# Activations of a hybrid decoder layer stored by chunks of columns: thirds of 387 instead of 345, 345 and 471

## The chip, the cores and the metric

The kernel runs on all 8 cores of one Trainium2 chip (two dies, cores 0 to 3 and 4 to 7). Each core runs the same program on its own inputs; nothing is sent between cores. The metric is the device time of the slowest core in microseconds, and a comparison rests on the median of several executions. Engines are named as in the profile: PE (TensorE), DVE (VectorE), ACT (ScalarE), POOL (GpSimd) and SP (SyncE, which here only issues DMAs).

## What is computed

One layer of a decoder with three groups of heads that share one input projection, for 4 prompts of 2048 tokens and 128 samples of 8 tokens, with 2048 features:

```
proj = x @ w_in                       # 2048 -> 6672 columns, split into the parts below
u = glu_a * sigmoid(glu_b);  hc = causal_dwconv(u, width 31);  layer norm;  silu(hc) * silu(conv_gate)
q, k, v = silu(causal_dwconv(qkv, width 4));  q, k normalised
S_t = a_t S_{t-1} + k_t u_t^T,  u_t = beta_t (v_t - a_t S_{t-1}^T k_t),  o_t = S_t^T q_t     # 8 heads of 128
o = rmsnorm(o) * silu(dn_gate);  mem = softmax(mq @ mem_k) @ mem_v * silu(mem_gate)          # 4 heads of 128
y = layer_norm(alpha * x + [conv | delta | mem] @ w_out)
```

The outputs are y and the new states: last rows of both convolutions, the delta state S, and keys and values of the memory.

## The kernel before, in words

A core takes one half of a prompt (1024 tokens) and 16 samples (128 tokens): 1152 own tokens. Since the delta rule is a recurrence over the whole prompt, each core also runs keys and values of the first half (the prefix, zeros on the cores of the first half). Activations stand feature-major in SBUF, as bf16, 16 blocks of 128 features: `xP`, 1027 columns of the prefix (3 rows of halo in front), and `xO`, 1182 columns of own tokens (30 rows of halo, 1024 prompt and 128 sample columns). They come from HBM as float32 and are cast by DMAs on POOL's queue: three for `xP` (L1279), two for `xO` (L1283), between them and around them the blocks of weights (`load_w`, L210, 128 columns of w_in each, a ring of four buffers). In both tensors a feature block k is a row of 1027 or 1182 columns, so what a DMA brings for one partition is written in 16 runs.

The first phase (block at L545 to about L1405) is an order written out by hand: `for b in range(-2, 18): for j in range(24)`, 24 slots a band, and every engine walks the same slots in its own list, with semaphores between them. A head index n is projected in band b = n - 2: n from 0 to 7 are the prefix (weights k and v), 8 to 15 own tokens (k, v, q and gate), 16 the conv gates, 17 the memory's keys and values. Each weight is applied in three chunks of columns j = 0, 1, 2 (L713, 16 matmuls each, one for each block of features). `chunk_cols` gives the columns: with 3 columns of halo 345, 345 and 343 for the prefix, 345, 345 and 471 for own tokens (the third holds the samples), and 384 three times for gates. `P_MM` spreads the matmuls evenly by their number over the 24 slots (4 a slot for n < 8, 8 a slot after). A chunk goes to PSUM bank `ci % 2`; the matmuls of chunk ci wait for the copy by ACT (`s_tap`) and the taps by DVE (`s_cv`) of chunk ci - 2.

Each q/k/v chunk then takes this way: ACT scales the bank by the last tap of the width-4 convolution (L927, for third chunks of own tokens after four small copies, L922 to L926), DVE adds three taps (L1196), ACT applies SiLU (L961), POOL squares (L1355). `CH3` holds the chunks' shares, 342, 342 and 340. In the same slots run: the steps of the WY form of head n = b + 1 (`a_step`), the recurrence of two heads in two lanes (`hop`, three slots for a tile of 128 tokens: L660/L662, L675/L676, L681/L685 on PE, with L1098, L932, L1107, L943 on DVE and ACT between them), and, from slot 62 on, the width-31 convolution: projections (L731, `CONV_CH`, 394 columns three times), and 31 taps on DVE (L1248).

The decays of the tokens are computed at slots 10 to 18 for the prefix and 50 to 58 for own tokens (`decays`, L620 reads all columns), transposed and stored as `trs` [64, 6, 128] and, for the samples, `trsS` [8, 3, 128], a buffer of its own. SP copies them into `rows` with many small DMAs: 24 at L558, 24 at L575, 3 for `trsS` at L581. PE needs the first three of them for step "D" of n = 0 (L764), and the last three for n = 16. SP walks its own list in order: before L581 it waits for the conv inputs of the last channel block and issues their output (L564, L565); after it come the loads of `sqkv` (L586), for which ACT waits at L922.

The outputs of the recurrence go through `osb`, one buffer [128, 2, 128] f32 for each lane, which ACT writes at L938; PE's L681 waits for it (`s_ts`).

The second phase (L1407 on) is the memory attention, the sample recurrence and the output projection. It reads `xO` in three chunks of 384 columns (`proj_fm`, L228) and uses the memory of `xO` as scratch afterwards (`xf`).

Of the kernel before, what the change touches and what calls it, by code (L numbers as in the profile page):

```python
# [53 lines left out]
def build_nc():  # L54
# [9 lines left out]
    xp_d = din("xp", [3, 128, 16, 345])  # L64
    xo_d = din("xo", [2, 128, 16, 591])
# [88 lines left out]
    with ExitStack() as es:  # L154
# [20 lines left out]
        xP = region[:, 0:16 * NP].rearrange("p (k n) -> p k n", k=16)  # L175
# [3 lines left out]
        xO = sb(es2, [128, 16, NO], BF)  # L179
# [45 lines left out]
        def proj_fm(e, bank, w, c0, n, key):  # L225

            for k in range(16):
                ins = e.matmul(out=psb[bank][:, 0:n], lhsT=wt(w)[:, k, :], rhs=xO[:, k, c0:c0 + n], start=k == 0, stop=k == 15)  # L228
            ins.then_inc(s_pj, 1)
# [39 lines left out]
        sgt = late[:, 0:788].bitcast(F32)  # L269
# [12 lines left out]
        accs = sb(dl2, [128, 684])  # L282
        acc = [accs[:, 342 * i:342 * i + 342] for i in range(2)]
# [15 lines left out]
        trsS = sb(dl2, [8, 3, 128], BF)  # L299
# [13 lines left out]
        usamp = region[:, 16 * NP:16 * NP + 1216].bitcast(F32).rearrange("p (s l) -> p s l", l=38)  # L313
# [231 lines left out]
        with nc.Block() as block:  # L545
# [63 lines left out]
            def _(e):  # L609
                def decays(f, i):  # L610
                    bx, by = psb[D_BANK[f][0]], psb[D_BANK[f][1]]
                    tiles = range(NT)[TILES[f]]
                    if i == 0:
                        e.wait_ge(s_wbd, 16)
                        for j in (0, 1, 2) if f == 0 else (3, 4):
                            e.wait_ge(s_x[j], 16)
                        for q, t in enumerate(tiles):
                            for k in range(16):
                                xt = xP[:, k, 3 + 128 * t:131 + 128 * t] if t < 8 else xO[:, k, O_OWN + 128 * (t - 8):O_OWN + 128 * (t - 7)]
                                ins = e.matmul(out=bx[:, 16 * q:16 * q + 16], lhsT=xt, rhs=wbd[:, k, :], start=k == 0, stop=k == 15)  # L620
# [28 lines left out]
                for b in range(-2, 18):  # L649
                    for j in range(24):  # L650
# [66 lines left out]
                        for c, jj, x, k0, k1 in C_MM.get(slot(b, j), []):  # L717
                            p, (c0, w) = 3 * c + jj, CONV_CH[jj]
                            if k0 == 0:
                                wait_w(e, ("C", c, x))  # L720
                                if p == 0:

                                    e.wait_ge(s_stA, 2)
                                    e.wait_ge(s_gp, 2)
                                    e.wait_ge(s_trs, 2)
                                if p and x:
                                    e.wait_ge(s_glu, p)
                                if not x:
                                    e.wait_ge(s_sg, 2 * p + 1)
                            for k in range(k0, k1 + 1):  # L730
                                ins = e.matmul(out=psb[4][:, 0:w], lhsT=wt(("C", c, x))[:, k, :], rhs=xO[:, k, c0:c0 + w], start=k == 0, stop=k == 15)  # L731
                            if k1 == 15:
                                ins.then_inc(s_cpj, 1)
# [126 lines left out]
            def _(e):  # L860
# [3 lines left out]
                def decays(f, i):  # L864
# [19 lines left out]
                    else:  # L884
                        e.wait_ge(s_gt, f + 1)
                        ins = e.copy(out=trs[:, 3 * f:3 * f + 3, :], in_=v3(by.bitcast(BF)[0:64, 0:384]))
                        if f == 1:
                            ins = e.copy(out=trsS[:], in_=v3(by.bitcast(BF)[0:8, 384:768]))
                        ins.then_inc(s_trs, 1)

                for b in range(-2, 18):
                    for j in range(24):

                        for c in P_END.get(prev(b, j, 1), []):
# [20 lines left out]
                            if c in OWNS:  # L915
# [10 lines left out]
                                e.copy(out=ost[h % 2][:, kind_of(c), 48:51], in_=bk[:, 340:343]).then_inc(s_pre, 1)  # L926
# [18 lines left out]
                        for c in P_END.get(prev(b, j, 3), []):  # L945
# [15 lines left out]
                            e.activation(out=dst[:, 342 * jj:342 * jj + w], in_=acc[CONVN[c] % 2][:, 0:w], func=AF.Silu).then_inc(s_sil, 1)  # L961
# [61 lines left out]
            def _(e):  # L1023
# [59 lines left out]
                for b in range(-2, 18):  # L1083
                    for j in range(24):
# [134 lines left out]
                        if slot(b, j) in C_GLU:  # L1219
# [54 lines left out]
            def _(e):  # L1274
# [123 lines left out]
        with ExitStack() as ph:  # L1398
# [43 lines left out]
            xf = xO[:].rearrange("p k n -> p (k n)").bitcast(F32)  # L1442
# [59 lines left out]
            with nc.Block() as block:  # L1502
# [65 lines left out]
                def _(e):  # L1568
# [8 lines left out]
                    for g in range(NSLOT):  # L1577
# [56 lines left out]
                        if key:  # L1634
# [5 lines left out]
                            proj_fm(e, PJ[key] % 2, w, O_OWN + MEM_CH[jj][0], 384, key)  # L1640
# [537 lines left out]
```

## Time and profile before

| | us |
|---|---|
| median of three runs (lowest) | 1343.38 (1340.74) |
| profiled execution, whole | 1348.57 |
| its span on the slowest core (core 7) | 1347.0 |
| spans of the 8 cores | 1329.0 to 1347.0 |
| PE busy (share of span) | 1074.6 (80%) |
| DVE busy | 845.4 (63%) |
| ACT busy | 600.8 (45%) |
| POOL busy | 591.6 (44%) |

The span is the time from the first to the last instruction of a core; the row above it has the launch around it. Busy shares are means over stages of different kinds; below, stretches are looked at one by one. The profile gives matmul ends by a model, so starts, and the time between starts, are the safer numbers. A DMA's time to landing runs from its issue to the last of its 16 completions, one for each DMA engine. "GB/s" counts bytes as written, bf16 where a DMA casts, and KB in the DMA view are 1024 bytes of the same kind.

### The profile page before, as it was taken

To read this page: it belongs to the slowest core of one execution; us is meant where nothing else is said; L and a number is where in the kernel's file an instruction comes from. 1 tells how busy PE (TensorE), PEld (TensorE's weight loads), DVE (VectorE), ACT (ScalarE), POOL (GpSimd) and SP (SyncE) were. 2 spreads that over 40 slices of the span, in tenths; PEclk is the share of its full clock that TensorE was granted. 3 is DMA by queue.
4 is the path that set the end of the run, shared out by engine and by line. 5 is a ranking of instruction groups with operands and counts; after the bars stand their busy time and mean duration, and the time that the engine had idled before them with its cause. 6 is when DMAs were issued, how large, how long until landed. Compare 5 with 4: busy or idle time off the path is not lost. (4 is left out here: it accounts for less than half of the span.)

```text
span 1347.0 us, 33114 instructions; the slowest of 8 cores (1329.0 to 1347.0 us)
## 1 busy us (share of the span) xinstructions
PE 1074.6 (80%) x11252; PEld 640.2 (48%) x11252; DVE 845.4 (63%) x1593; ACT 600.8 (45%) x1420; POOL 591.6 (44%) x629
## 2 busy tenths in 40 slices
PE   1677996797779788978788899999866788499994
PEld 0445553454446455645455555555643445244442
DVE  0244448967975898486788867664541464457777
ACT  0343553453435344444455555655442455323333
POOL 2032147865882966278342423424311001346653
PEclk9787898798789899999899999999987899699998
DMA  9991131032114112422132221422465848967772
GB/s 139 156 139 18 18 65 17 18 49 42 18 24 67 33 33 40 67 42 37 33 55 38 41 49 33 84 52 34 80 115 93 144 88 156 195 203 231 242 227 115
DMA packets 56067, 112.18 MB, mean 83 GB/s; under 512 B 21072, under 2 KB 35792, under 8 KB 53072
## 3 DMA queue, kind: packets, MB, share of 16 engines
q0 software_dynamic: 23712, 66.79, 30.6%
q1 hardware_dynamic: 32192, 43.28, 10.9%
q8 instruction: 95, 1.56, 0.5%
q14 instruction: 68, 0.56, 0.1%
HBM read 156.38 MB, written 21.07 MB: 132 GB/s over the span
## 5 line engine op out<-in xcount | busy, mean ns | idle before, releaser
L713 PE MATMUL ps<-t 128*128 128x345 bf16 (+3 forms) x2496 | 496.8, 343 | 59.2 <-DMA t<-xp 35.3
L713 PEld LDWEIGHTS ps<-t 128*128 128x128 bf16 x2496 | 233.8, 103 | 204.2 <-issue 68.6
L1196 DVE SCALAR_TENSOR_TENSOR t<-ps,t 128x342 f32<-128x342 f32 (+1 forms) x360 | 204.8, 569 | 97.2 <-ACT t L927 81.2
L1248 DVE SCALAR_TENSOR_TENSOR t<-t 128x1024 f32<-128x1024 f32 x120 | 166.5, 1388 | 5.0
L210 POOL DMA_DIRECT2D t<-w_blk x76 | 45.1, 593 | 258.2 <-PE ps L713 154.9
L1660 PE MATMUL ps<-t 128*128 128x512 bf16 x576 | 133.4, 387 | 3.7 <-DVE t L1845 3.7
L1355 POOL TENSOR_TENSOR t<-t 128x342 bf16<-128x342 bf16 (+1 forms) x72 | 58.9, 819 | 157.1 <-ACT t L961 140.2
L1375 POOL TENSOR_SCALAR t<-t 128x128 f32<-128x128 f32 x120 | 109.3, 911 | 12.6 <-POOL t L1377 10.3
L1176 DVE TENSOR_TENSOR t<-ps,t 128x512 bf16<-128x512 f32 x85 | 58.7, 690 | 75.7 <-PE ps L829 73.9
L927 ACT ACTIVATE t<-ps,t 128x342 f32<-128x342 f32 (+1 forms) x120 | 66.1, 551 | 86.5 <-PE ps L713 86.0
L943 ACT CAST t<-t 128x128 bf16<-128x128 f32 x128 | 38.6, 301 | 142.5 <-DVE t L1107 115.9
L1377 POOL TENSOR_TENSOR t<-t 128x128 f32<-128x128 f32 x120 | 82.8, 690 | 18.1 <-POOL t L1375 0.4
L1660 PEld LDWEIGHTS ps<-t 128*128 128x128 bf16 x576 | 54.6, 99 | 70.3 <-issue 9.5
L961 ACT ACTIVATE t<-t 128x342 bf16<-128x342 f32 (+1 forms) x120 | 59.0, 491 | 59.7 <-DVE t L1196 59.3
L660 PE MATMUL ps<-t 128*128 128x128 bf16 x120 | 27.8, 232 | 69.4 <-ACT t L943 69.1
L731 PE MATMUL ps<-t 128*128 128x394 bf16 x384 | 78.7, 338 | 2.2 <-DVE t L1229 2.2
L228 PE MATMUL ps<-t 128*128 128x384 bf16 x384 | 70.5, 339 | 5.4 <-PEq L545 5.4
L1107 DVE SCALAR_TENSOR_TENSOR t<-t,ps 128x128 f32<-128x128 f32 x120 | 40.9, 340 | 43.6 <-PE ps L685 28.2
L1080 DVE TENSOR_TENSOR t<-ps,t 128x1024 bf16<-128x1024 bf16 x34 | 41.4, 1217 | 35.2 <-PE ps L782 18.4
L1389 POOL TENSOR_TENSOR t<-t 128x2 f32<-128x2 f32 x32 | 22.3, 701 | 77.0 <-DVE t L1256 77.0
L228 PEld LDWEIGHTS ps<-t 128*128 128x128 bf16 x384 | 38.6, 102 | 36.4 <-issue 14.7
L1338 POOL TENSOR_TENSOR t<-t 64x512 bf16<-64x512 bf16 x34 | 44.4, 1307 | 24.5 <-DVE t L1153 21.2
(254 smaller groups left out, 2042.6 us busy)
## 6 DMA issues: line engine op xcount, KB each, us to landing
t<-w_blk POOLq DMA_DIRECT2D x76, 512.0 KB, 5.5
t<-xres SPq DMA_DIRECT2D x18, 512.0 KB, 5.3
t<-sdelta SPq DMA_DIRECT2D x16, 512.0 KB, 6.5
odelta_s<-t SPq DMA_DIRECT2D x16, 512.0 KB, 4.0
y<-t SPq DMA_DIRECT2D x8, 1024.0 KB, 4.7
t<-w_out POOLq DMA_DIRECT2D x3, 2048.0 KB, 27.8
t<-xo POOLq DMA_DIRECT2D x2, 2364.0 KB, 68.4
t<-ck POOLq DMA_DIRECT2D x4, 1024.0 KB, 9.2
```

Source lines behind the costliest of these rows:

```text
L228: ins = e.matmul(out=psb[bank][:, 0:n], lhsT=wt(w)[:, k, :], rhs=xO[:, k, c0:c0 + n], start=k == 0, stop=k == 15)
L713: ins = e.matmul(out=psb[ci % 2][:, 0:n_], lhsT=wt(w)[:, k, :], rhs=m[:, k, c0:c0 + n_], start=k == 0, stop=k == 15)
L731: ins = e.matmul(out=psb[4][:, 0:w], lhsT=wt(("C", c, x))[:, k, :], rhs=xO[:, k, c0:c0 + w], start=k == 0, stop=k == 15)
L927: e.activation(out=acc[CONVN[c] % 2][:, 0:w], in_=bk[:, 3:3 + w], func=AF.Copy, scale=pv[:, PV_QW + 4 * fc + 3:PV_QW + 4 * fc + 4]).then_i ...
L961: e.activation(out=dst[:, 342 * jj:342 * jj + w], in_=acc[CONVN[c] % 2][:, 0:w], func=AF.Silu).then_inc(s_sil, 1)
L1176: e.tensor_tensor(out=Yn[:].rearrange("p t n -> p (t n)"), in0=psb[7], in1=Yb[(k - 1) % 2][:].rearrange("p t n -> p (t n)"), op=ALU.add).t ...
L1196: ins = e.scalar_tensor_tensor(out=av[:, 0:w], in0=bk[:, q:q + w], scalar=pv[:, PV_QW + 4 * fc + q:PV_QW + 4 * fc + q + 1], in1=av[:, 0:w] ...
L1248: o.inc(e.scalar_tensor_tensor(out=hv, in0=src, scalar=cw, in1=hv, op0=ALU.mult, op1=ALU.add))
L1355: e.tensor_tensor(out=dst[:, a0:a0 + w], in0=q[:, a0:a0 + w], in1=q[:, a0:a0 + w], op=ALU.mult).then_inc(s_sqr, 1)
L1375: o.inc(e.tensor_scalar(out=utap[:], in0=usamp[:, :, q:q + 8], scalar1=cw, scalar2=None, op0=ALU.mult))
L1377: ins = e.tensor_tensor(out=hs, in0=hs, in1=utap[:], op=ALU.add)
L1660: ins = e.matmul(out=psb[OB[u]][:], lhsT=mixT[:, k, 128 * ti:128 * ti + 128], rhs=wo[k // 4][:, k % 4, 512 * nb:512 * nb + 512], start=k = ...
```

## The change

1. `xP` and `xO` become lists of three tensors, one for each chunk, each with its own halo of 3 columns (30 for the first of `xO`), so that the columns on a border are stored twice: 387, 387 and 259 columns for the prefix, 414, 387 and 387 for own tokens. The host lays out the inputs in the same way (`xp0` to `xp2`, `xo0` to `xo2`), and each partition's share of a chunk is one run at both ends of the DMA. There are three DMAs for `xO` instead of two.
2. All chunks follow: `CH3` 384, 384, 256; `CONV_CH` 414, 384, 384. Own q/k/v chunks have 387 columns each.
3. `accs` grows from 684 to 768 columns. To make room `trsS` is placed in the first output buffer `osb[0]`, and ACT waits before its first write there until all 27 later copies into `rows` have landed.

The diff, cut:

```diff
-CH3 = [(0, 342), (342, 342), (684, 340)]
-CONV_CH = [(0, 394), (394, 394), (788, 394)]
+XP_W, XO_W, XO_OWN = [387, 387, 259], [414, 387, 387], [30, 3, 3]
+CH3 = [(0, 384), (384, 384), (768, 256)]
+CONV_CH = [(0, 414), (414, 384), (798, 384)]
...
-        xP = region[:, 0:16 * NP].rearrange("p (k n) -> p k n", k=16)
+        xP = [region[:, 16 * 387 * j:16 * (387 * j + XP_W[j])].rearrange("p (k n) -> p k n", k=16) for j in range(3)]
...
-        xO = sb(es2, [128, 16, NO], BF)
+        xall = sb(es2, [128, 16 * sum(XO_W)], BF)
+        xO = [xall[:, 16 * sum(XO_W[:j]):16 * sum(XO_W[:j + 1])].rearrange("p (k n) -> p k n", k=16) for j in range(3)]
...
-        accs = sb(dl2, [128, 684])
+        accs = sb(dl2, [128, 768])
...
-        trsS = sb(dl2, [8, 3, 128], BF)
+        trsS = osb[0][0:8, :, :].rearrange("p x n -> p (x n)")[:, 0:192].bitcast(BF).rearrange("p (r n) -> p r n", n=128)
...
             if n < 8:
-                return xP, 342 * j, [345, 345, 343][j]
+                return xP[j], 0, XP_W[j]
             if x < 3 and n < 16:
-                return xO, O_Q0 + 342 * j, [345, 345, 471][j]
-            return xO, O_OWN + 384 * j, 384
+                return xO[j], XO_OWN[j] - 3, 387
+            return xO[j], XO_OWN[j], 384
...
                         for j in (0, 1, 2) if f == 0 else (3, 4):
-                            e.wait_ge(s_x[j], 16)
+                            e.wait_ge(s_x[j], 32 if j == 4 else 16)
...
-                                sv = bk[:, 343:471].rearrange("p (s l) -> p s l", l=8)
+                                sv = bk[:, 259:387].rearrange("p (s l) -> p s l", l=8)
...
                         if r == 1 and n >= 8:
                             L, h = n % 2, n % 8
+                            if not L and ot_no(n, t) == 1:
+                                e.wait_ge(s_rows2, 16 * 27)
...
-                for i, (c0, c1) in enumerate(((0, 345), (345, 687), (687, NP))):
-                    e.dma_start(out=xP[:, :, c0:c1], in_=xp_d[i][:, :, 0:c1 - c0]).then_inc(s_x[i], 16)
+                for i in range(3):
+                    e.dma_start(out=xP[i], in_=xp_d[i]).then_inc(s_x[i], 16)
                 for w in (("P", 0, 1), ("P", 1, 0), ("P", 1, 1)):
                     load_w(e, w)
-                for i in range(2):
-                    e.dma_start(out=xO[:, :, 591 * i:591 * i + 591], in_=xo_d[i]).then_inc(s_x[3 + i], 16)
+                for i in range(3):
+                    e.dma_start(out=xO[i], in_=xo_d[i]).then_inc(s_x[min(3 + i, 4)], 16)
```

No engine's instructions change their order; their shapes do, and two places differ. On POOL, at the program's start, the DMAs stood so before (t are SBUF tensors, the sizes partitions x blocks x columns):

```order
L1276 DMA t<-w_bd 128x256
L210 DMA t<-w_blk 128x2048
L1279 DMA t<-xp 128x16x345
L1279 DMA t<-xp 128x16x342
L1279 DMA t<-xp 128x16x340
L210 DMA t<-w_blk 128x2048 x3
L1283 DMA t<-xo 128x16x591 x2
```

and now so:

```order
L1281 DMA t<-w_bd 128x256
L211 DMA t<-w_blk 128x2048
L1284 DMA t<-xp 128x6192 x2
L1284 DMA t<-xp 128x4144
L211 DMA t<-w_blk 128x2048 x3
L1288 DMA t<-xo 128x6624
L1288 DMA t<-xo 128x6192 x2
```

Each chunk of x is one long run for a partition, and the queue has one DMA more. On ACT, in band b = 8, slots 1 to 5, where the first output of a recurrence is copied to `osb` (L938 before, L943 now), the list was

```order
L977 ACTIVATE t<-ps 128x1024 [waits s_aPE,s_aPOOL,s_aDVE]
L932 ACTIVATE t<-ps,t 128x128 [waits s_bum0]
L938 ACTIVATE t<-ps,t 128x128
L927 ACTIVATE t<-ps,t 128x342 [waits s_pj,s_psil]
L932 ACTIVATE t<-ps,t 128x128 [waits s_bum1]
L961 ACTIVATE t<-t 128x342 [waits s_pcv,s_bkq0]
```

and is

```order
L982 ACTIVATE t<-ps 128x1024 [waits s_aPE,s_aPOOL,s_aDVE]
L935 ACTIVATE t<-ps,t 128x128 [waits s_bum0]
L943 ACTIVATE t<-ps,t 128x128 [waits s_rows2]
L930 ACTIVATE t<-ps,t 128x384 [waits s_pj,s_psil]
L935 ACTIVATE t<-ps,t 128x128 [waits s_bum1]
L966 ACTIVATE t<-t 128x384 [waits s_pcv,s_bkq0]
```

The copy to `osb` now waits for SP's small DMAs, and everything behind it on ACT's list stands behind that wait.

## Rows read from the trace of the kernel before

**Rows 1.** Timeline of PE, 22 to 48 us (start, us, what, idle before).
```profile
23.58 4.69 PE L713 MATMUL ps<-t 128*128 128x345 bf16 x16 [23.58 <-DMA t<-xp]
34.45 4.38 PE L713 MATMUL ps<-t 128*128 128x345 bf16 x16 [6.19 <-DMA t<-xp]
44.40 3.60 PE L713 MATMUL ps<-t 128*128 128x343 bf16 x12 [5.57 <-DMA t<-xp]
```

**Rows 2.** DMA issues (KB each, median us to landing) and POOL's issue of xp.
```profile
t<-xp POOLq DMA_DIRECT2D x1, 1380.0 KB, 20.5
t<-xp POOLq DMA_DIRECT2D x1, 1368.0 KB, 30.2
t<-xp POOLq DMA_DIRECT2D x1, 1360.0 KB, 38.8
...
t<-w_blk POOLq DMA_DIRECT2D x76, 512.0 KB, 5.5
...
2.84 3.45 POOL L1279 DMA_DIRECT2D t<-xp  x3
```

**Rows 3.** Weight blocks issued at 2 to 3 us and at 6 to 8 us.
```profile
L210 POOL DMA_DIRECT2D t<-w_blk x1: 556/556/556, 2.3 to 2.3; - x1
...
DMA to landing us min/median/max: 10.4/10.4/10.4
...
L210 POOL DMA_DIRECT2D t<-w_blk x3: 536/541/552, 6.3 to 7.4; - x3
...
DMA to landing us min/median/max: 41.0/43.6/45.9
```

**Rows 4.** Timeline of PE, 566 to 582 us.
```profile
567.95 1.35 PE L713 MATMUL ps<-t 128*128 128x345 bf16 x8
...
571.66 0.22 PE L681 MATMUL ps<-t 128*128 128x128 bf16 x1
...
571.77 1.76 PE L713 MATMUL ps<-t 128*128 128x471 bf16 x8
...
576.74 1.34 PE L713 MATMUL ps<-t 128*128 128x345 bf16 x8 [1.05 <-DVE t L1196]
```

**Rows 5.** Windows: stretch, busy PE, PEld, DVE, ACT, POOL, clock, DMA share, GB/s.
```profile
13.00:37.00 24.00, 7.24 (x25) 3.58 (x26) 1.72 (x3) 2.32 (x3) 0.75 (x1) 0.88 1.14 146
44.00:48.00 4.00, 3.60 (x18) 2.02 (x19) 0.00 (x0) 0.00 (x0) 0.00 (x0) 0.50 1.01 165
...
1053.00:1064.00 11.00, 7.58 (x36) 4.30 (x35) 5.51 (x11) 6.98 (x17) 0.59 (x1) 0.92 0.96 175
```

**Rows 6.** Timelines of SP and PE: the first small copies into rows.
```profile
67.31 16.92 SPq L558 DMA_DIRECT2D t<-t  x24
...
75.00 0.38 PE L764 MATMUL ps<-t 128*128 128x512 bf16 x1 [3.55 <-DMA t<-t]
```

**Rows 7.** Windows, 430 to 860 us.
```profile
430.00:860.00 430.00, 370.76 (x4074) 227.54 (x4071) 329.39 (x654) 217.44 (x603) 219.36 (x258) 0.96 0.27 46
```

**Rows 8.** Waits of PE, 430 to 860 us (us in total, times, longest).
```profile
PE ps L713 <- DVE t L1196: 15.7, 19, 1.4
```

**Rows 9.** Groups by form, 112 to 960 us, DVE (busy us, mean ns, idle before).
```profile
L1196 DVE SCALAR_TENSOR_TENSOR t<-ps,t 128x342 f32<-128x342 f32 x216 | 122.8, 569 | 19.4 <-ACT t L927 9.5 <-DVE t L1196 0.5
...
L1213 DVE SCALAR_TENSOR_TENSOR t<-t 128x128 f32<-128x128 f32 x72 | 25.7, 357 | 7.9 <-DVE t L1213 0.5
```

**Rows 10.** Timeline of SP, 560 to 577 us.
```profile
567.44 0.62 SPq L565 DMA_DIRECT2D oconv_new<-t  x1
568.16 5.37 SPq L581 DMA_DIRECT2D t<-t  x3
...
574.17 0.43 SPq L586 DMA_DIRECT2D t<-sqkv  x1
```

**Rows 11.** Timeline of ACT, 566 to 582 us.
```profile
570.33 0.37 ACT L938 ACTIVATE t<-ps,t 128x128 f32<-128x128 f32 x1
...
577.96 0.24 ACT L922 COPY t<-t 128x48 f32<-128x48 f32 x1 [2.80 <-DMA t<-sqkv]
```

More of the change, by code:

```diff
@@ L61, in dout @@
         return nc.dram_tensor(name, list(shape), dt, kind="ExternalOutput").ap()
-    xp_d = din("xp", [3, 128, 16, 345])
-    xo_d = din("xo", [2, 128, 16, 591])
+    xp_d = [din("xp%d" % j, [128, 16, XP_W[j]]) for j in range(3)]
+    xo_d = [din("xo%d" % j, [128, 16, XO_W[j]]) for j in range(3)]
     xres = din("xres", [NM, 2048])
@@ L223, in wt, with proj_fm @@
             return wsl[W_SLOT[w][0]]
-        def proj_fm(e, bank, w, c0, n, key):
+        def proj_fm(e, bank, w, j, n, key):
             for k in range(16):
-                ins = e.matmul(out=psb[bank][:, 0:n], lhsT=wt(w)[:, k, :], rhs=xO[:, k, c0:c0 + n], start=k == 0, stop=k == 15)
+                ins = e.matmul(out=psb[bank][:, 0:n], lhsT=wt(w)[:, k, :], rhs=xO[j][:, k, XO_OWN[j]:XO_OWN[j] + n], start=k == 0, stop=k == 15)
             ins.then_inc(s_pj, 1)
@@ L268, in build_nc @@
         aqS = [aq[0][:, 4:8, :], sb(dl2, [128, 4, 128], BF)[:], late[:, 512:1024].rearrange("p (t n) -> p t n", n=128)]
-        sgt = late[:, 0:788].bitcast(F32)
+        sgt = late[:, 0:828].bitcast(F32)
         vTs = sb(dl2, [128, 8, 128], BF)
@@ L281, in build_nc @@
         vT = [sb(dl2, [128, 1024], BF) for _ in range(2)]
-        accs = sb(dl2, [128, 684])
-        acc = [accs[:, 342 * i:342 * i + 342] for i in range(2)]
+        accs = sb(dl2, [128, 768])
+        acc = [accs[:, 384 * i:384 * i + 384] for i in range(2)]
         kvst = [accs[:, 256 * i:256 * i + 256] for i in range(2)]
@@ L310, in build_nc @@
         X1T = sb(dl2, [64, 8, 64], BF)
-        usamp = region[:, 16 * NP:16 * NP + 1216].bitcast(F32).rearrange("p (s l) -> p s l", l=38)
+        usamp = region[:, 16 * sum(XP_W):16 * sum(XP_W) + 1216].bitcast(F32).rearrange("p (s l) -> p s l", l=38)
         s_sg, s_glu, s_ctap, s_up, s_un, s_chist = (sem("s_c" + x) for x in ("sg", "glu", "tap", "up", "un", "hist"))
@@ L615, in decays @@
                         for j in (0, 1, 2) if f == 0 else (3, 4):
-                            e.wait_ge(s_x[j], 16)
+                            e.wait_ge(s_x[j], 32 if j == 4 else 16)
                         for q, t in enumerate(tiles):
                             for k in range(16):
-                                xt = xP[:, k, 3 + 128 * t:131 + 128 * t] if t < 8 else xO[:, k, O_OWN + 128 * (t - 8):O_OWN + 128 * (t - 7)]
+                                xc, c0 = (xP[t // 3], 3) if t < 8 else (xO[(t - 8) // 3], XO_OWN[(t - 8) // 3])
+                                c0 += 128 * (t % 3 if t < 8 else (t - 8) % 3)
+                                xt = xc[:, k, c0:c0 + 128]
                                 ins = e.matmul(out=bx[:, 16 * q:16 * q + 16], lhsT=xt, rhs=wbd[:, k, :], start=k == 0, stop=k == 15)
@@ L730, in _ @@
                             for k in range(k0, k1 + 1):
-                                ins = e.matmul(out=psb[4][:, 0:w], lhsT=wt(("C", c, x))[:, k, :], rhs=xO[:, k, c0:c0 + w], start=k == 0, stop=k == 15)
+                                ins = e.matmul(out=psb[4][:, 0:w], lhsT=wt(("C", c, x))[:, k, :], rhs=xO[jj][:, k, XO_OWN[jj] - (30 if jj == 0 else 0):XO_OWN[jj] - (30 if jj == 0 else 0) + w], start=k == 0, stop=k == 15)
                             if k1 == 15:
@@ L887, in decays @@
                         if f == 1:
-                            ins = e.copy(out=trsS[:], in_=v3(by.bitcast(BF)[0:8, 384:768]))
+                            ins = e.copy(out=trsS, in_=v3(by.bitcast(BF)[0:8, 384:768]))
                         ins.then_inc(s_trs, 1)
@@ L1440, in build_nc @@
             stb = [at(ar, 78464 + 32 * i, [8]) for i in range(3)]
-            xf = xO[:].rearrange("p k n -> p (k n)").bitcast(F32)
+            xf = xall[:].bitcast(F32)
             Ss = [at(ar, 60416, [16, 128]), at(xf, 0, [16, 128])]
@@ L2128 @@
             xo[0:30] = x_prompt[b, 994:1024]
-        xpt = np.zeros((3, 128, 16, 345), np.float32)
-        for i, (c0, c1) in enumerate(((0, 345), (345, 687), (687, NP))):
-            xpt[i, :, :, 0:c1 - c0] = xp[c0:c1].reshape(c1 - c0, 16, 128).transpose(2, 1, 0)
+        part = lambda a, c0, n: C(a[c0:c0 + n].reshape(n, 16, 128).transpose(2, 1, 0))
         sl = slice(16 * c, 16 * c + 16)
         in_maps.append({
-            "xp": xpt, "xo": C(xo.reshape(2, 591, 16, 128).transpose(0, 3, 2, 1)), "xres": own,
+            "xp0": part(xp, 0, 387), "xp1": part(xp, 384, 387), "xp2": part(xp, 768, 259),
+            "xo0": part(xo, 0, 414), "xo1": part(xo, 411, 387), "xo2": part(xo, 795, 387), "xres": own,
             "mt": C(mem_prompt[b].reshape(256, 16, 128).transpose(2, 1, 0)),
```

13 lines of the change are left out of this document (6 added, 7 removed).

## The prediction

> **What bounds the kernel now.** I read the chip from its start to its end. First the timeline of PE over the first 48 us [rows 1]: PE starts its three first chunks of columns at 23.58, 34.45 and 44.40 us, and each time what ended its idle time (23.58, 6.19 and 5.57 us, 35.3 us together) is the landing of a piece of xp. Nothing else can run ahead of these chunks, so the first 44 us are set by the DMA queue. Then the DMA view [rows 2]: what stands in the queue ahead of the last piece of xp, and when each piece is there. After 112 us the DMA share is small; the stretch 430 to 860 us [rows 7] has PE busy for 370.8 of 430 us and DVE for 329.4. There each engine runs its own list in order, and a wait on one slot's result is passed round: what is left of idle time on PE is short, as its 19 waits for DVE's taps, 15.7 us in all [rows 8]. From 1023 us on comes the second phase, which the change touches only by names and by three equal chunks.
>
> **The change part by part.** Columns are conserved: 345+345+343 = 1033 = 387+387+259, and 345+345+471 = 1161 = 3 x 387, and 3 x 394 = 414+384+384. Eight matmuls of 471 columns took 1.76 us and eight of 345 took 1.35 us [rows 4]: 51 ns each for 126 columns, 0.41 ns a column at full clock. The number of matmuls is unchanged, so PE's sum is unchanged: 0. The same holds for the taps on DVE: 569 ns for 342 columns and 357 ns for 128 [rows 9] make 1.0 ns a column, 613 ns for 384 and 483 ns for 256, and per weight 3 x (613+613+483) against 3 x 3 x 569: within 0.01 us. Zero as a sum; what the new shares do to the waits comes below.
>
> Loading x. A partition's share of a chunk was 16 runs of 345 (342, 340) columns in bf16, 690 bytes each; it becomes one run of 6192 or 4144 columns, 12,384 or 8,288 bytes. How fast do they land? The weight block ahead of xp is issued at 2.30 us and lands 10.4 us later, at 12.75; xp's pieces, issued from 2.84 us on and 1.15 us apart, land at 23.3, 34.2 and 44.0 us (20.5, 30.2 and 38.8 us after their issues) [rows 2, 3]. That is 4108 KB in 31.2 us, 132 KB/us. The three weight blocks behind them, whose runs are 2048 columns (4,096 bytes), land 43.6 and 45.9 us after issues at 6.8 and 7.4 us, the last at 53.3: 3 x 512 KB in 9.3 us, 165 KB/us. The mean rate over all engines says it less strongly: 146 GB/s while only xp moves and 165 GB/s while only weight blocks do [rows 5]. The landing counts the slowest of the 16 engines, and that is what PE waits for, so I take the landings. At 165 KB/us the new 4132 KB need 25.0 us in place of 31.2: the pieces land at 22.1, 31.5 and 37.7 us, and the last is 6.2 us earlier. The first is a little earlier though it is 12% larger. Bounds: by the mean rates 31.2 x (1 - 146/165) = 3.6 us; by the 175 GB/s of the output weights, whose runs are 16 KB [rows 5], 7.2 us; by rate unchanged, a loss of 0.2 us. I take 6.2 as the new runs are at least as long as those of the weight blocks.
>
> The Trainium skill ("DMA: Bandwidth & Descriptors", Specifications) has a rule against this: a transfer reaches line rate from 512 bytes up, and 690 is over that. By it the front of the kernel would gain nothing and the sum would be some 5 us higher. The measured landings disagree with it in this kernel, and I leave it a chance below.
>
> What follows x in the queue. SP copies 24 small rows from 67.31 us on, 16.92 us of issuing, and PE at 75.00 us waits 3.55 us for the first three of them [rows 6]. They cross xo, which is still landing. A run of 12.1 KB on one of 16 engines takes 12.1 x 16 / 165 = 1.2 us. If each of three small copies stands behind one more such run, that is 3.6 us; if they pass as before, 0. Both are bounds; I take 1.0, since the issue on SP and not the transport sets most of those 7.7 us. Front of the kernel: -6.2 + 1.0 = -5.2 us. POOL's issues get shorter (1.15 us each for xp now, 0.56 for a weight block [rows 2, 3]) and there is one more; POOL has nothing to do until 33 us, so that costs nothing.
>
> The new wait. The rows of the samples (trsS) now lie in the first output buffer of lane 0, so ACT's first write there (L938, at 570.33 us, [rows 11]) must wait for the three copies that read them. SP issues these right after the two conv outputs, and on this core the first issue was held up, so that the three took 568.16 + 5.37 = 573.53 us [rows 10]. With a good 1 us to land that is 574.7, 4.4 us after ACT is ready. Behind L938 on ACT stand the tap of the next chunk, the next copy of u, and a SiLU; PE's L681 at 571.66 us needs L938 and PE is held until about 575.1, 3.4 us [rows 4]. Some of it comes back: ACT then stands idle for 2.80 us before 577.96 us because of a load of sqkv that SP issues at 574.2 us [rows 10, 11], and that load isn't delayed by ACT. PE has idle time of its own there too (1.05 us at 576.74 [rows 4]). I take 2.7 us of 4.4; bounds 1 and 4.4.
>
> New shares in the bands with own columns (430 to 860 us). PE's first two chunks of each weight get 42 columns longer, 16 x 42 x 0.41 ns = 0.28 us each, the third 0.55 us shorter. The bank of a chunk is asked for again two chunks later. So the third chunk's slow end (ACT has four more copies there) gets 0.28 us more cover, and the second chunk's bank is asked for 0.55 us sooner. One helps and one hurts; between -8 (half of the 15.7 us gone) and +7 (below) I take +0.5.
>
> Sum against the profiled execution, span 1347.0 and 1348.6 us in all: -5.2 + 2.7 + 0.5 = -2.0, 1346.6 us. That execution lies 5.2 us above the median of the runs shown, so the forecast for the median is **1341 us**, which no measurement of this kernel can tell from no change.
>
> **The rivals.** (a) Run length doesn't matter above 512 bytes: xp lands at 44.1 us, the sum is +3.4 and the time 1347 us. For it speaks the small difference of mean rates [rows 5], against it the landings. Chance 0.12. (b) Balance pays: own columns in equal thirds let PE run at an even pace, half of the 15.7 us of waits for taps and as much of what they cause goes: 8 us less, 1333 us. For it speaks that the wait sits on one engine which is busy 86% of the stretch [rows 7, 8]; against it, that PE is already held by work elsewhere, as ACT. Chance 0.13. (c) The other side: the bank wait at the first chunk of a weight, as the 1.05 us at 576.74 us [rows 4], grows. The second chunk ends 0.55 us later and its taps take 3 x 44 ns more, so the bank comes free 0.7 us later in the band, while the work in between has shrunk; in 8 bands 5.6 us, and with 0.4 us at some 4 third chunks +7: 1348 us. It decides, and the kernel ends slower than before, when these waits grow by over 2.5 us in all, 0.3 us a band. For it: the same wait comes again and again [rows 8]; against: DVE and ACT may be the ones that are late there, and then PE's later end is covered. Chance 0.15. (d) The forecast: 0.60, on its own 1335 to 1348.
>
> **How the numbers follow.** 1341 is the likeliest. The range reaches over (b) and (c) and the bounds of x's landing and of ACT's wait: 1333 to 1351. More than 2% either way would need 27 us. x can give 7.2 at the most, balance 8 more. Faster 0.02, within 0.95, slower 0.03.
>
> **What would show it.** In the profile after: chunks of PE at about 22, 32 and 38 us rather than 23.6, 34.5 and 44.4 (by (a) 24, 36 and 44); a mean rate of 165 GB/s or more over 13 to 37 us; PE's wait for the small copies between 3.5 and 7 us; a wait of ACT of 2 to 5 us before its first write to the output buffer, near 565 us; PE's waits for taps between 430 and 860 us near 16 us (8 by (b), over 20 by (c)); and matmuls of 387 columns at 162 ns apart. What would make me wrong: a wait that moves from the landing of x to something later in the first 112 us, or a band that is longer by more than 1 us.

## The result and the profile after

| | before | after |
|---|---|---|
| median of all executions, us | 1342.36 | 1353.02 |
| lowest, us | 1339.71 | 1348.9 |
| ratio, 95% interval | | 1.0078, 1.0059 to 1.0097 |
| span of a core, mean of 8 cores and of the executions compared | 1335.1 | 1344.6 |
| mean granted clock over the same | 0.9095 | 0.9060 |

The changed kernel is slower by 10.5 us (0.0078 x 1342.36). That is under 2%, but the interval is well clear of no change, the sign is the other one, and 1353 lies outside the range given. The last two rows are means over every core of every execution compared (of before, 19 that stood beside the first experiments): the whole chip is slower, not one unlucky core. In some executions the cores of one die run at a lower granted clock and take some per cent longer; ratios, intervals and means of cores leave these out here and below, medians in us do not.

The page of the profile after, its lines on the span and the engines:

```profile
span 1347.4 us, 33116 instructions; the slowest of 8 cores (1339.7 to 1347.4 us)
...
PE 1080.7 (80%) x11252; PEld 641.3 (48%) x11252; DVE 846.8 (63%) x1593; ACT 599.2 (44%) x1420; POOL 586.3 (44%) x630
```

The shares are those of before, within a point. The profiled execution of after is the fastest of its eight runs (1348.9 us), that of before lies 5 us above its median, so the two spans (1347.0 and 1347.4) hide the difference. What follows therefore compares places in the program, on the same core or as a mean of all eight.

**The start.** Timeline of PE, core 7 of after (start, us, what, idle before), against [rows 1, 6]:

```profile
23.18 5.19 PE L716 MATMUL ps<-t 128*128 128x387 bf16 x16 [23.18 <-DMA t<-xp]
...
32.00 4.23 PE L716 MATMUL ps<-t 128*128 128x387 bf16 x16 [3.63 <-DMA t<-xp]
...
38.88 2.76 PE L716 MATMUL ps<-t 128*128 128x259 bf16 x12 [2.65 <-DMA t<-xp]
...
73.77 0.58 PE L767 MATMUL ps<-t 128*128 128x512 bf16 x1 [8.53 <-DMA t<-t]
```

The third chunk starts 5.5 us sooner (38.88 for 44.40), but PE then stands 8.53 us before the small copies, where it stood 3.55, and is only 1.2 us ahead at 73.77. As means of all cores: PE's wait for the small copies is 7.3 us (2.7 before), the last piece of xp lands at 38.0 us (42.2 before), the first small copy is issued at 59.7 (65.6), and PE's matmul behind it starts at 71.7 (73.0). Of 5.9 us won, PE keeps 1.3. The window 13 to 37 us (columns as in [rows 5]) shows the rate forecast, and fuller engines:

```profile
13.00:37.00 24.00, 9.42 (x32) 4.19 (x32) 1.85 (x3) 2.96 (x4) 0.82 (x1) 0.93 0.99 165
```

**The bands.** I took the start of PE's first small product of each band (128x1, L746 before and L749 after), which stands in every kernel, and averaged over the cores, after minus before: -5.9 us in band -1, -3.2 in the next (the small copies), -2.3 in band 6, -0.8 in band 8, +1.3 at the start of band 12, +4.3 and +6.8 at the next two. Bands 12 and 13 lose 2.9 and 2.5 us, and so on every core within 0.1 us. Those two bands on core 7, before and after (columns as in [rows 5], the clock third from the end). Before:

```profile
801.40:853.20 51.80, 47.98 (x574) 30.04 (x572) 36.26 (x90) 31.42 (x95) 17.86 (x22) 1.00 0.26 45
853.20:905.50 52.30, 48.05 (x571) 29.99 (x570) 36.33 (x90) 31.38 (x96) 18.28 (x21) 1.00 0.35 65
```

After:

```profile
798.10:852.80 54.70, 49.56 (x571) 30.94 (x570) 36.35 (x90) 31.22 (x95) 17.90 (x21) 0.97 0.25 43
852.80:907.60 54.80, 49.80 (x572) 31.05 (x570) 36.49 (x90) 31.21 (x95) 18.24 (x21) 0.97 0.34 62
```

DVE, ACT and POOL are busy to within 0.2 us as before; the work is the same. In band 12 PE is busy 1.6 us longer and idle 1.3 us longer, and its clock is no longer full. Where this happens, in PE's timeline of before:

```profile
825.22 0.69 PE L807 MATMUL ps<-t 64*64 64x64 bf16 x32
...
825.97 1.34 PE L713 MATMUL ps<-t 128*128 128x345 bf16 x8
828.98 0.44 PE L816 MATMUL ps<-t 64*64 64x64 bf16 x16 [1.67 <-ACT t L987]
```

and of after:

```profile
822.10 0.69 PE L810 MATMUL ps<-t 64*64 64x64 bf16 x32
...
822.86 1.48 PE L716 MATMUL ps<-t 128*128 128x387 bf16 x8
826.65 0.55 PE L819 MATMUL ps<-t 64*64 64x64 bf16 x16 [2.31 <-ACT t L992]
...
828.17 2.49 PE L716 MATMUL ps<-t 128*128 128x387 bf16 x8
830.60 0.44 PE L819 MATMUL ps<-t 64*64 64x64 bf16 x16
```

L819 (L816) is step L1 of the WY form, which needs ACT's copy of the bank that the step before it (L0: L807, L810) filled. PE waits 2.31 us for it in place of 1.67, and behind the longer wait it works at half clock for 3.4 us: eight matmuls of 387 columns, 1.31 us at full clock, fill the 2.43 us from 828.17 to 830.60. ACT, before and then after (band starts at 801.43 and 798.10 us):

```profile
821.43 0.55 ACT L927 ACTIVATE t<-ps,t 128x342 f32<-128x342 f32 x1 [2.62 <-PE ps L713]
...
826.10 0.24 ACT L922 COPY t<-t 128x48 f32<-128x48 f32 x1 [2.05 <-DVE t L1213]
...
828.22 0.62 ACT L987 CAST t<-ps 128x512 bf16<-128x512 f32 x1
```

```profile
818.97 0.58 ACT L930 ACTIVATE t<-ps,t 128x384 f32<-128x384 f32 x1 [2.71 <-PE ps L716]
...
823.80 0.24 ACT L925 COPY t<-t 128x48 f32<-128x48 f32 x1 [2.10 <-DVE t L1218]
...
825.88 0.62 ACT L992 CAST t<-ps 128x512 bf16<-128x512 f32 x1
```

Counted from the band's start, the first copy for the samples stands at 24.67 us before and 25.70 after, and the cast that PE waits for at 26.79 and 27.78. PE itself handed over its bank only 0.2 us later (L807 at 23.79, L810 at 24.00). The lateness starts with the second chunk: ACT waits for PE to finish it and scales it at 20.00 us of the band before and 20.87 after, and with the longer taps on DVE in between this is 1.03 us at the samples' copy, which waits for DVE (L1213, L1218). So the two first chunks of a weight, 42 columns longer on PE, ACT and DVE, make the engines behind PE come 1 us late to the third chunk's small copies and to the cast queued behind them, while PE catches up most of it in its third chunk, which got shorter.

The same exchange stands in PE's waits over 430 to 860 us (us in total, times, longest), against [rows 8] and its neighbours of before, core 3:

```profile
PE ps L713 <- DVE t L1196: 16.0, 18, 1.5
PE ps L816 <- ACT t L987: 15.3, 6, 3.5
PE ps L660 <- ACT t L943: 15.2, 14, 3.4
```

and of after, core 3:

```profile
PE ps L663 <- ACT t L948: 18.8, 14, 4.0
PE ps L819 <- ACT t L992: 18.6, 6, 4.6
PE ps L716 <- DVE t L1201: 13.2, 14, 1.3
```

The wait for taps that I had watched shrank by 2.8 us. The two waits for ACT (the WY step, and L663, where a tile of the recurrence needs the state that ACT copies at L948) grew by 3.3 and 3.6 us, and I had not listed them.

### The profile page after: what moved, and what is told of

Its sections match the earlier page's. It is cut to its first block and busy times, and to the rows that moved or that the text cites. A ratio compares the mean times of both kernels' runs of the same rounds, so it can differ in the third digit from the quotient of the medians.

```text
span 1347.4 us, 33116 instructions; the slowest of 8 cores (1339.7 to 1347.4 us)
## 1 busy us (share of the span) xinstructions
PE 1080.7 (80%) x11252; PEld 641.3 (48%) x11252; DVE 846.8 (63%) x1593; ACT 599.2 (44%) x1420; POOL 586.3 (44%) x630
## 5 line engine op out<-in xcount | busy, mean ns | idle before, releaser
L716 PE MATMUL ps<-t 128*128 128x387 bf16 (+2 forms) x2496 | 499.7, 343 | 54.8 <-DMA t<-xp 30.2
L1201 DVE SCALAR_TENSOR_TENSOR t<-ps,t 128x384 f32<-128x384 f32 (+1 forms) x360 | 204.5, 568 | 96.0 <-ACT t L930 79.6
L1360 POOL TENSOR_TENSOR t<-t 128x384 bf16<-128x384 bf16 (+1 forms) x72 | 58.3, 810 | 170.5 <-ACT t L966 149.5
L1380 POOL TENSOR_SCALAR t<-t 128x128 f32<-128x128 f32 x120 | 112.1, 935 | 12.6 <-POOL t L1382 10.3
L930 ACT ACTIVATE t<-ps,t 128x384 f32<-128x384 f32 (+1 forms) x120 | 65.8, 549 | 98.6 <-PE ps L716 98.6
L948 ACT CAST t<-t 128x128 bf16<-128x128 f32 x128 | 38.3, 300 | 140.1 <-DVE t L1112 114.4
L1382 POOL TENSOR_TENSOR t<-t 128x128 f32<-128x128 f32 x120 | 78.9, 657 | 18.1 <-POOL t L1380 0.4
L966 ACT ACTIVATE t<-t 128x384 bf16<-128x384 f32 (+1 forms) x120 | 58.6, 489 | 56.7 <-DVE t L1201 56.5
L663 PE MATMUL ps<-t 128*128 128x128 bf16 x120 | 28.1, 235 | 67.4 <-ACT t L948 67.3
L734 PE MATMUL ps<-t 128*128 128x384 bf16 (+1 forms) x384 | 78.7, 338 | 1.6 <-DVE t L1234 1.6
L1085 DVE TENSOR_TENSOR t<-ps,t 128x1024 bf16<-128x1024 bf16 x34 | 41.4, 1216 | 41.1 <-PE ps L785 26.4
L2031 POOL TENSOR_TENSOR t<-t 128x2048 f32<-128x2048 f32 (+1 forms) x10 | 40.3, 4034 | 32.7 <-DVE t L1917 32.7
```

Source lines behind the costliest of these rows:

```text
L716: ins = e.matmul(out=psb[ci % 2][:, 0:n_], lhsT=wt(w)[:, k, :], rhs=m[:, k, c0:c0 + n_], start=k == 0, stop=k == 15)
L930: e.activation(out=acc[CONVN[c] % 2][:, 0:w], in_=bk[:, 3:3 + w], func=AF.Copy, scale=pv[:, PV_QW + 4 * fc + 3:PV_QW + 4 * fc + 4]).then_i ...
L966: e.activation(out=dst[:, CH3[jj][0]:CH3[jj][0] + w], in_=acc[CONVN[c] % 2][:, 0:w], func=AF.Silu).then_inc(s_sil, 1)
L1201: ins = e.scalar_tensor_tensor(out=av[:, 0:w], in0=bk[:, q:q + w], scalar=pv[:, PV_QW + 4 * fc + q:PV_QW + 4 * fc + q + 1], in1=av[:, 0:w] ...
L1360: e.tensor_tensor(out=dst[:, a0:a0 + w], in0=q[:, a0:a0 + w], in1=q[:, a0:a0 + w], op=ALU.mult).then_inc(s_sqr, 1)
L1380: o.inc(e.tensor_scalar(out=utap[:], in0=usamp[:, :, q:q + 8], scalar1=cw, scalar2=None, op0=ALU.mult))
```

## The experiments

Each kernel ran beside before on one chip; ratios are to before. Before is run anew beside them: its median is 1343.49 us for the first four and 1343.93 for the last four.

**Own chunks alone.** Before with the new shares of own columns only; x is stored and loaded as before (`CH3P` are the shares of the prefix, `CH3` those of own tokens). `accs` has 768 columns, and `trsS` stands in lane 1's output buffer, here and in every kernel made from before; the width-31 convolution keeps its 394 columns.

```diff
-CH3 = [(0, 342), (342, 342), (684, 340)]
+CH3P = [(0, 342), (342, 342), (684, 340)]
+CH3 = [(0, 384), (384, 384), (768, 256)]
-                return xO, O_Q0 + 342 * j, [345, 345, 471][j]
+                return xO, O_Q0 + 384 * j, 387
```

> The kernel before with one part of the change alone: own tokens in three chunks of 387 columns (with 384, 384, 256 for what follows); x is stored and loaded as before, the prefix keeps 345, 345, 343. The samples' rows of the decays lie in the output buffer of lane 1, whose first write comes a band later. Theory A (the new shares of own columns cost the time: PE reaches ACT's hand-over of the WY steps with less work in between, waits longer there and then gets half its clock for some microseconds): slower than before by 6 to 10 us, PE's wait for ACT's copies (L987) in bands 12 and 13 about 2.3 us each instead of 1.7, and about 52 us a band grown to 54.7. Theory B (the loss comes from the start, the small copies behind long runs, and from the new wait of ACT): no change, within 2 us.

Measured: 1354.68 us, ratio 1.0078 (1.0053 to 1.0103). The loss is that of after, though this kernel lacks the gain of the start; it is half a us over the 6 to 10 expected. The same band 12 of core 7:

```profile
791.40:845.90 54.50, 49.53 (x573) 30.87 (x572) 36.33 (x90) 31.32 (x94) 17.96 (x21) 0.97 0.26 43
```

54.5 us and a clock of 0.97, as in after. xO has here the old row of 1182 columns, and matmuls of 387 columns stand 165 ns apart, so neither storing by chunks nor its new addresses is the cause. The shares are.

**The prefix alone.** Before with the prefix stored and loaded by chunks 387, 387, 259; own tokens as before.

```diff
-        xP = region[:, 0:16 * NP].rearrange("p (k n) -> p k n", k=16)
+        xP = [region[:, 16 * 387 * j:16 * (387 * j + XP_W[j])].rearrange("p (k n) -> p k n", k=16) for j in range(3)]
...
-                    e.dma_start(out=xP[:, :, c0:c1], in_=xp_d[i][:, :, 0:c1 - c0]).then_inc(s_x[i], 16)
+                    e.dma_start(out=xP[i], in_=xp_d[i]).then_inc(s_x[i], 16)
```

> The kernel before with the other part alone: the prefix stored by chunks of 387, 387 and 259 columns, one run for each partition; own tokens as before (345, 345, 471, two DMAs of short runs). Theory A: the pieces of xp are there at 22, 32 and 38 us, the wait for the small copies is back at 3 us since they cross short runs again, bands of own tokens are as before; faster than before by 3 to 6 us. Theory B: the prefix's shares cost as much as the start gains, no change within 2 us.

Measured: 1340.61 us, ratio 0.9975 (0.996 to 0.999), 3.4 us faster. PE on core 7:

```profile
39.57 1.52 PE L715 MATMUL ps<-t 128*128 128x259 bf16 x12 [1.68 <-DMA t<-xp]
...
67.17 0.38 PE L766 MATMUL ps<-t 128*128 128x512 bf16 x1 [2.49 <-DMA t<-t]
```

x is as early as in after, and the small copies hold PE only 2.49 us: 67.17 against 73.77. SP issues the first of them at nearly the same time, 60.22 us here and 60.77 in after. So it is not the issue by SP that makes them late in after, but what they cross.

**Short runs, everywhere and for xo alone.** After with each row of the source padded by one column, so that a partition's share of a chunk goes in 16 runs again; once for xp and xo, once for xo alone.

```diff
-    xo_d = [din("xo%d" % j, [128, 16, XO_W[j]]) for j in range(3)]
+    xo_d = [din("xo%d" % j, [128, 16, XO_W[j] + 1]) for j in range(3)]
...
-                    e.dma_start(out=xO[i], in_=xo_d[i]).then_inc(s_x[min(3 + i, 4)], 16)
+                    e.dma_start(out=xO[i], in_=xo_d[i][:, :, 0:XO_W[i]]).then_inc(s_x[min(3 + i, 4)], 16)
```

> The kernel after with the same chunks and the same memory in SBUF, but each source row in HBM padded by one column, so that all DMAs of x go in 16 short runs for a partition again. If run length sets the landing: pieces at 24, 36 and 44 us and a wait for the small copies of 3 us in place of 7.3. The start then loses 6 us and wins back 4.5, so 1 to 3 us slower than the kernel after. If the landing came from something else (three tensors, POOL's shorter issue) the pieces land at 22.5, 32 and 38.5 us as after, and the wait stays at 7 us.

Measured with short runs everywhere: 1373.26 us, ratio 1.0078 (1.005 to 1.0106), from three of its six executions; so no slower than after, where 1 to 3 us were expected, but the interval is wide. The window 13 to 37 us and PE's two places:

```profile
13.00:37.00 24.00, 8.25 (x26) 3.72 (x27) 1.85 (x3) 2.39 (x3) 0.82 (x1) 0.89 1.17 148
```

```profile
41.34 2.40 PE L716 MATMUL ps<-t 128*128 128x259 bf16 x12 [2.44 <-DMA t<-xp]
...
69.88 0.38 PE L767 MATMUL ps<-t 128*128 128x512 bf16 x1 [1.19 <-DMA t<-t]
```

Same bytes, same chunks, same SBUF: 148 GB/s with short runs and 165 with long ones, and the last piece lands at 41.7 us in place of 38.0 (means of cores). Run length is worth 3.7 us of landing. And yet PE passes the small copies at 69.88, sooner than after does at 73.77.

> The kernel after with short runs for own tokens alone (xo padded by one column in HBM), the prefix in long runs. If the small copies wait behind the long runs of xo: xp lands as after (38 us), PE's wait for the first three small copies falls from 7.3 to 3 us, and band -1 ends 4 us earlier; 3 to 4 us faster than the kernel after. If they wait for another reason (SP issues earlier, while more transfers are under way), the wait stays at 7 us and the time too.

Measured with short runs for xo alone: 1351.84 us, ratio 1.0054 (1.0034 to 1.0074).

```profile
39.02 1.52 PE L716 MATMUL ps<-t 128*128 128x259 bf16 x12 [1.46 <-DMA t<-xp]
...
66.65 0.38 PE L767 MATMUL ps<-t 128*128 128x512 bf16 x1 [2.52 <-DMA t<-t]
```

With long runs for xp and short ones for xo both gains are kept: x at 39.0 and the small copies passed at 66.65, a wait of 2.52 for 8.53. Averaged over the cores the wait is 2.7 us before, 2.2 here, 7.3 in after. Long runs of xo cost the start 4.5 us (71.7 against 67.25); in the time it is 1.0078 - 1.0054 = 0.0024, 3.2 us, though the two intervals overlap; the mean span of a core is 3.9 us shorter (1340.7 for 1344.6). In the traces of core 7 a packet of 12,384 bytes keeps its DMA engine busy for 1.19 us and one of 774 bytes for 0.09 us. That the small copies wait behind such packets fits this, but no run shows it by itself.

With this the parts add up: own shares +0.0078, prefix -0.0025, together 1.0053, and the kernel that has these two and no long xo runs measured 1.0054. So what else it has of the change (xo by chunks, the width-31 convolution's 414, 384, 384, the wait in lane 0) adds nothing that can be told.

**The dose.** The kernel of the prefix experiment with other own chunks: 366, 366, 429, and 325, 325, 511 (as far as a bank of 512 columns lets it go). The diff is that of the first; the second has 322, 322, 380 and the same form.

```diff
-CH3 = [(0, 342), (342, 342), (684, 340)]
+CH3 = [(0, 363), (363, 363), (726, 298)]
-                return xO, O_Q0 + 342 * j, [345, 345, 471][j]
+                return xO, O_Q0 + 363 * j, [366, 366, 429][j]
```

> The kernel of e2_prefix_only (1340.6 us) with own tokens in chunks of 366, 366 and 429 columns, half way from 345, 345, 471 to the 387 of the kernel after. Theory A (columns moved ahead of the hand-over from PE to ACT in the WY steps make PE wait there afterwards): PE's wait for ACT in step L1 of bands 12 and 13 is 2.0 us, between 1.67 and 2.3; the time 2 to 5 us over e2. If half the clock follows only from a longer wait, bands 12 and 13 keep full clock here, and the loss is nearer to 2 us. Theory B (it is the equal width, or 387 alone with its row step, that costs): no order by width.

> The kernel of e2_prefix_only with own tokens in chunks of 325, 325 and 511 columns: the same number of columns, shared the other way than in the change. Theory A: the wait in step L1 falls from 1.67 us to about 1.35 us, the bands of own tokens get 0.3 to 0.5 us shorter each, 2 to 4 us faster than e2. Against it: the third chunk now has 380 columns of its own for ACT and DVE and may be late for its bank, then the time stays or is up to 3 us worse.

Measured: 1348.14 us, ratio 1.0028 (1.0014 to 1.0043) for 366, and 1336.18 us, ratio 0.9932 (0.9919 to 0.9945) for 325. With all four:

| first two own chunks | ratio | band 12, core 7 | PE's wait at step L1 |
|---|---|---|---|
| 325 | 0.9932 | 51.6 us | 1.34 us |
| 345 | 0.9975 | 51.8 us | 1.67 us (kernel before) |
| 366 | 1.0028 | 53.9 us | 1.99 us |
| 387 (short runs of xo) | 1.0054 | 54.7 us (after) | 2.31 us (after) |

The waits came as expected. The times went the way expected, but further: against the prefix kernel 366 is 7.1 us slower (2 to 5 expected) and 325 is 5.8 us faster (2 to 4 expected). The wait rises by 0.32 to 0.33 us for every 20 or so columns. The rows of step L1, for 366 and for 325, then band 12 of both:

```profile
819.47 0.44 PE L818 MATMUL ps<-t 64*64 64x64 bf16 x16 [1.99 <-ACT t L991]
```

```profile
810.65 0.44 PE L818 MATMUL ps<-t 64*64 64x64 bf16 x16 [1.34 <-ACT t L991]
```

```profile
791.50:845.40 53.90, 49.36 (x572) 30.67 (x570) 36.27 (x90) 31.28 (x96) 17.84 (x21) 0.97 0.25 44
```

```profile
783.40:835.00 51.60, 47.87 (x572) 30.10 (x570) 36.26 (x90) 31.31 (x94) 17.79 (x21) 1.00 0.25 46
```

Between 345 and 366 the band jumps by 2.1 us, of which the wait itself is 0.3: there the clock leaves 1.00, which the expectation for 366 had not reckoned with. Yet step L1 of these two bands is not the whole of it: of what 325 gains in the profiled executions (7.1 us, mean of cores), bands 12 and 13 hold 0.4 and bands 7 to 9 hold 4.0. The other waits move too. The waits of the 325 kernel, 430 to 860 us, core 3:

```profile
PE ps L715 <- DVE t L1200: 20.4, 22, 1.5
PE ps L818 <- ACT t L991: 15.7, 7, 4.0
PE ps L662 <- ACT t L947: 12.0, 13, 3.1
```

The waits for taps are the longest of all kernels, 20.4 us, in the fastest of them. This wait and the recurrence's run against each other: 20.4 and 12.0 with 325 columns, 16.0 and 15.2 with 345, 13.2 and 18.8 with 387. I read the first as slack of the projections and the second as part of the chain of the recurrence, tile after tile; their sum is nearly the same in all three, and no run took one away alone.

**The new wait moved.** After with `trsS` in the output buffer of lane 1, whose first write comes later in the band.

```diff
-        trsS = osb[0][0:8, :, :].rearrange("p x n -> p (x n)")[:, 0:192].bitcast(BF).rearrange("p (r n) -> p r n", n=128)
+        trsS = osb[1][0:8, :, :].rearrange("p x n -> p (x n)")[:, 0:192].bitcast(BF).rearrange("p (r n) -> p r n", n=128)
-                            if not L and ot_no(n, t) == 1:
+                            if L and ot_no(n, t) == 1:
```

> The kernel after with the samples' rows in the output buffer of lane 1 instead of lane 0, so that ACT's wait for SP's copies comes a band later, when they have long landed. If the new wait costs what PE waits behind it in band 8 (2.3 us): 1 to 2.3 us faster than the kernel after. If other waits of that band take its place: no change.

Measured: 1355.79 us, ratio 1.0082 (1.0066 to 1.0098); no gain, where 1 to 2.3 us were expected. The wait is there in after: ACT at L943 on core 7, and PE's waits over 550 to 620 us:

```profile
571.68 0.37 ACT L943 ACTIVATE t<-ps,t 128x128 f32<-128x128 f32 x1 [3.46 <-DMA t<-t]
```

```profile
PE ps L716 <- DVE t L1201: 2.3, 4, 0.9
PE ps L684 <- ACT t L943: 2.3, 1, 2.3
PE ps L819 <- ACT t L992: 2.2, 1, 2.2
PE ps L663 <- ACT t L948: 1.8, 2, 1.1
```

and with the wait moved:

```profile
PE ps L716 <- DVE t L1201: 3.8, 4, 1.2
PE ps L663 <- ACT t L948: 2.6, 3, 1.1
PE ps L819 <- ACT t L992: 2.2, 1, 2.2
```

PE's 2.3 us at L684 are gone, and 1.5 us more for taps and 0.8 us more for L948 stand in their place: together the same 2.3.

**Covering the wait at L1.** After, with 16 matmuls of 256 columns into an unused half of a bank ahead of step L1's wait, in bands 9 to 15. They add work whose result nothing reads.

```diff
+                            if k == 1 and n >= 10:
+                                for _ in range(16):
+                                    e.matmul(out=psb[4][:, 256:512], lhsT=ident_b, rhs=cb[:, CB_COLM:CB_COLM + 256], start=True, stop=True)
                             e.wait_ge(s_aS, A_ACT[n, "Q%d" % k])
```

> The kernel after with 16 added matmuls of 256 columns into an unused part of a PSUM bank, put into PE's wait of 2.3 us ahead of step L1 in bands 9 to 15; their results are used by nobody. At full clock they take 16 x 109 ns = 1.7 us, less than the wait. If the fall of the granted clock to half in bands 12 and 13 comes from that idle time: the clock stays at full there, each of these bands gets 1.7 us shorter, in all 3 to 7 us faster than the kernel after. If the clock falls for another reason: no change, or slower by what the added matmuls push back.

Measured: 1352.72 us, ratio 1.0064 (1.005 to 1.0079). Timeline of PE and band 12, core 7:

```profile
823.64 1.91 PE L817 MATMUL ps<-t 128*128 128x256 bf16 x16
...
825.92 0.44 PE L822 MATMUL ps<-t 64*64 64x64 bf16 x16 [0.37 <-ACT t L995]
```

```profile
797.40:850.40 53.00, 50.02 (x587) 31.63 (x586) 36.35 (x90) 31.21 (x94) 17.91 (x21) 1.00 0.25 44
```

L822 starts 28.5 us into the band, as in after (826.65 - 798.10), so the filler delays nothing there. What it removes is idle time, and with it the fall of the clock: the band takes 53.0 us for 54.7. So the clock makes 1.7 of the band's 2.9 us, and the lateness itself the other 1.2; band 13 gains 1.5 of its 2.5. By the band starts (means of cores, against after), this kernel gains 5.7 us from the start of band 9 to that of band 14; 2.2 us it had lost ahead of band 9, where the two kernels do the same.

And yet the mean span of a core is 1344.8 us, that of after (1344.6), with the mean granted clock back at 0.9095; the ratio is 1.9 us better where 3 to 7 were expected, and its interval overlaps that of after. In after PE waits at step L1 for 4.60, 2.87, 2.87, 2.31 and 2.26 us in bands 9 to 13, but not at all in band 14 and 0.43 us in band 15 (core 7). There the 16 matmuls fill no wait and are added work. Band 14 of the filler kernel:

```profile
931.69 1.91 PE L817 MATMUL ps<-t 128*128 128x256 bf16 x16
933.53 0.44 PE L822 MATMUL ps<-t 64*64 64x64 bf16 x16
```

Band 14 gives back 3.0 us and what follows 2.6. So this kernel shows that the clock falls behind the idle time, and its price in two bands; how much of the 10.5 us the clock makes, its time can't tell.

## Why the prediction was wrong, by its steps

- **New shares in the bands with own columns: +0.5, bounds -8 to +7. This is the step that failed.** Alone they cost 10.5 us (own chunks alone), outside both bounds. The term was priced by one wait, that for taps, and I argued from columns conserved that PE, DVE and ACT have the same work, which the windows confirm. PE's two waits for ACT (L816 for L987, L660 for L943), each as large in before as that for taps (15.3 and 15.2 us), had no term. And each of the three shares is placed among the WY steps and the recurrence, and 42 columns sooner on PE, ACT and DVE make ACT about 1 us later for work of other chains queued behind it. The sign that I named, a band longer by more than 1 us, came true at 2.9 and 2.5 us. Rival (c), slower by 7 us, had the direction but not the mechanism: its waits for taps fell from 16.0 to 13.2 us, where over 20 stood. Rival (b), that equal thirds pay, is refuted by the dose: each step towards equal shares is slower.
- **x's landing: -6.2.** The mechanism held, run length counts beyond 512 bytes: 165 GB/s as forecast, chunks of PE at 23.2, 32.0 and 38.9 us. The size did not: the mean over cores is -4.2 us, and run length alone makes 3.7, what the lower bound by the mean rates said (3.6). I had taken before's landing from core 7, the latest of eight (43.95 us; the earliest 41.4), and so overstated the term by some 2 us. The sum also set KB of 1024 bytes a us beside GB/s; put right, 165 GB/s gives 5.6 in place of 6.2. Rival (a) and with it the Trainium skill's rule ("DMA: Bandwidth & Descriptors", Specifications), that a transfer reaches line rate from 512 bytes up, isn't what the chip did for these casting DMAs: runs of 518 to 774 bytes moved at 146 to 148 GB/s, runs of 8,288 and 12,384 bytes at 165.
- **The small copies' wait: +1.0, bounds 0 to 3.6.** On the mean the wait grew by 4.5 us (2.7 to 7.3), past the upper bound; in the time it is 3.2. I took the low end since SP's issue set most of those us; the short-run xo kernel shows that it was the transport. On core 7 the wait was 8.53 us, where 3.5 to 7 stood on the list.
- **ACT's new wait: +2.7.** It was there, 3.46 us on core 7 and 2.1 to 4.2 on the others, and PE's wait behind it 2.3 us. But moving it away gained nothing: other waits were ready to take its place. PE's waits over 550 to 620 us on core 7 come to 8.6 us with it, 8.6 with it moved, and 8.7 in before, where PE has no wait at L681 in that stretch. The cost was not the delay but the delay less what the next waits would have held anyway; that is about 0.
- **PE's sum: 0.** Nearly. Matmuls of 387 columns stand 167 ns apart in after, where 162 stood among the signs; 147 ns for 345 columns and 0.41 ns a column more make 164. Over the kernel all such small differences come to some 4 us of PE at most. With 165 ns in the kernel with own chunks alone, which shows the full loss, they are not its cause; how much they add is not measured.

The right sum by what the runs show: own shares +10.5, prefix with its earlier x -3.4, long runs of xo in front of the small copies +3.2, the new wait 0: +10.3 against +10.5 measured. Each of the first three has an interval of 2 to 3.4 us either way, so that they meet so closely is in part luck.

What stays open: the traces locate less than the times show. In the profiled executions the mean core of own chunks alone is 6.4 us longer than before, and of after 4.9, while over all runs compared the mean core is 8.7 and 9.5 us longer. Of this, 5.4 us are bands 12 and 13, and 3.6 bands 6 to 11, where the waits for ACT grew; other bands give some back, and I didn't take it apart further. How much of the loss is the clock's stays open too: from the start of band 7 to that of band 15 PE is at half clock for 23.9 us before, 36.3 with own chunks alone, but 27.7 in after, though step L1 is as late there (means of cores). Nor was it tried to speed up ACT's cast at step L1 by itself, so that the lateness of ACT is the cause rests on the traces and on the order by width.

## What to carry to other kernels

Where engines walk a fixed list of slots, conserving the sum of work doesn't conserve time: price a change of shares by what each engine reaches next and who waits for that, at every wait of the bottleneck and not only at the one on the tensor that is changed; a share that grows before a hand-over to another engine costs, and the uneven split can be the balanced one. A wait removed or added in front of others is worth only the difference to the next of them. Where a filler is put into waits to hold the clock, see that every place has the wait. Take a landing time that carries a term from all cores, and when a bulk transfer is made faster by longer runs, ask which small transfers cross it.

A kernel that beats both came out of this: the prefix in long runs by chunks of 387, 387, 259 and own chunks of 325, 325, 511, at 1336.18 us, 0.9932 of before.

## What the runs showed of the hardware

- Casting DMAs wrote 146 to 148 GB/s with 518 to 774 bytes to a run in SBUF and 165 GB/s with runs of 8 to 12 KB, the same bytes to the same places; the last of 4.1 MB landed 3.7 us sooner.
- Small copies on another queue paid for that: with xo in long runs the first three of them held PE 7.3 us on the mean of cores, with xo in short runs 2.2.
- In band 12 (core 7) the granted clock stayed at 2.4 GHz behind waits of 1.34 and 1.67 us at step L1, and fell to 1.2 GHz behind waits of 1.99 and 2.31 us, for 3.4 us; with the wait of 2.31 us filled by unused matmuls it stayed, and the band was 1.7 us shorter. In bands without such a wait the same matmuls were added work.
